# One group of paged decode attention issued after every query block of prompt attention

## The diff under test

`mla_sample` becomes a generator that yields after each group of pages. It is created before the head loop, advanced once after every query block, and run to its end behind the loop. The projection of the 16 sample columns, before the last column block of every head, is done for all heads ahead of the loop, and the tiles of both parts live at the same time.

```diff
--- before.py
+++ after.py
@@ -1128,17 +1128,39 @@
                     k.mm(bank[:, :], ckvT[:, rc, j * 128:(j + 1) * 128], wuv[:, rc, :], rc == 0, rc == 1, [ckvT, wuv], [bank])
                 k.cp("act" if j % 2 else "dve", V[:, j, :, 0:64], bank[:, :].rearrange("p (h d) -> p h d", h=8), [bank], [], accs=[V])
                 P.ps_release(bank)
-            QT = [k.tile(m2a, [96, NTOK], BF16, "QT") for _ in range(2)]
+            QT = [k.tile(m2a, [96, TP], BF16, "QT") for _ in range(2)]
             KT = [k.tile(m2a, [96, TP], BF16, "KT") for _ in range(2)]
             rt = [k.tile(m2a, [96, 512], F32, "ropet") for _ in range(2)]
             pT = [k.tile(m2a, [128, 4, 128], BF16, "pT") for _ in range(2)]
             rcp = k.tile(m2a, [128, 2], F32, "rcp")
             nblk = 0
+            csf = csfs[0]
+            k.load("sp", csf, csf[64:96, 0, 0:16], i["cos_fm"][:, TP:TP + 16])
+            k.load("sp", csf, csf[64:96, 1, 0:16], i["sin_fm"][:, TP:TP + 16], accs=True)
+            ba, bb = P.ps_alloc(), P.ps_alloc()
+            for h in range(8):
+                for kc in range(3):
+                    k.mm(ba[0:96, h * 16:(h + 1) * 16], wuq[:, kc, h * 96:(h + 1) * 96], cqT[:, kc, TP:TP + 16], kc == 0, kc == 2, [wuq, cqT], [ba])
+                for kc in range(3):
+                    k.mm(bb[0:96, h * 16:(h + 1) * 16], wqr[:, kc, h, :], cqT[:, kc, TP:TP + 16], kc == 0, kc == 2, [wqr, cqT], [bb])
+            k.cp("act", qn_s[:, :, :], ba[0:64, 0:128].rearrange("p (h t) -> p h t", h=8), [ba], [qn_s])
+            r_ = rt[0]
+            cos_b = csf[64:96, 0, 0:16].unsqueeze(1).to_broadcast([32, 8, 16])
+            sin_b = csf[64:96, 1, 0:16].unsqueeze(1).to_broadcast([32, 8, 16])
+            rv = r_[64:96, 0:128].rearrange("p (h t) -> p h t", h=8)
+            k.tt("dve", rv, ba[64:96, 0:128].rearrange("p (h t) -> p h t", h=8), cos_b, ALU.mult, [ba, csf], [r_])
+            k.tt("dve", qr_s[64:96, :, :], bb[64:96, 0:128].rearrange("p (h t) -> p h t", h=8), sin_b, ALU.mult, [bb, csf], [qr_s])
+            k.tt("pool", qr_s[64:96, :, :], qr_s[64:96, :, :], rv, ALU.add, [qr_s, r_], [qr_s])
+            P.ps_release(ba)
+            P.ps_release(bb)
+            nblk = 1
+            m2b = contextlib.ExitStack()
+            sgen = mla_sample(k, l, m2b, cqT, ckvT, krT, ckvs, wuk, wuv, qn_s, qr_s)
             BLK = 512
             for h in range(8):
                 qt, kt = QT[h % 2], KT[h % 2]
-                for c0 in range(0, NTOK, BLK):
-                    n = min(BLK, NTOK - c0)
+                for c0 in range(0, TP, BLK):
+                    n = min(BLK, TP - c0)
                     csf = csfs[nblk % 2]
                     nblk += 1
                     k.load("sp", csf, csf[64:96, 0, 0:n], i["cos_fm"][:, c0:c0 + n])
@@ -1155,8 +1177,6 @@
                     k.tt("pool", qt[64:96, c0:c0 + n], qt[64:96, c0:c0 + n], r_[64:96, 0:n], ALU.add, [qt, r_], [qt])
                     P.ps_release(ba)
                     P.ps_release(bb)
-                k.cp("pool", qn_s[:, h, :], qt[0:64, TP:TP + 16], [qt], [], accs=[qn_s])
-                k.cp("pool", qr_s[64:96, h, :], qt[64:96, TP:TP + 16], [qt], [], accs=[qr_s])
                 k.cp("pool", kt[64:96, :], krT[64:96, 0:TP], [krT], [kt])
                 for c0 in range(0, TP, BLK):
                     n = min(BLK, TP - c0)
@@ -1185,11 +1205,12 @@
                     P.op("dve", lambda e: e.reciprocal(rcp[:, 0:1], acc[:, 64:65]), reads=[acc.b], writes=[rcp.b])
                     k.ts("dve", o_all[:, qi, h * 64:(h + 1) * 64], acc[:, 0:64], rcp[:, 0:1], None, ALU.mult, None, [acc, rcp], [], accs=[o_all])
                     P.ps_release(acc)
+                    next(sgen, None)
+            for _ in sgen:
+                pass
             P.barrier()
+            m2b.close()
             m2a.close()
-            with contextlib.ExitStack() as m2b:
-                mla_sample(k, l, m2b, cqT, ckvT, krT, ckvs, wuk, wuv, qn_s, qr_s)
-                P.barrier()
             wg = k.tile(m2, [128, 8, 512], BF16, "wg")
             wo = k.tile(m2, [128, 4, 1024], BF16, "mwo")
             load_w_cast(k, wg, wg, i["w_in"][l][:, OFF["gate"]:OFF["gate"] + 512], 512)
@@ -1314,6 +1335,7 @@
             P.ps_release(sc)
             for pg in range(npg):
                 k.mm(acc[0:32, 0:257], PT_[:, pg, :], L4b[:, pg, :], g0 == 0 and pg == 0, False, [PT_, L4b], [acc])
+            yield
         sc = P.ps_alloc()
         ov = sc[0:16, 0:32].rearrange("p (h t) -> p h t", h=8)
         k.mm(ov, ckvT[:, 0, TP:TP + 16], qlat[:, 0, :, qs], True, False, [ckvT, qlat], [sc])
```

## What the kernel has to compute

```python
cq = rms_norm(mla_cq, mla_q_norm_w)
q = (cq @ mla_w_uq).reshape(nb, nt, MLA_HEADS, MLA_NOPE + MLA_ROPE)
q_nope, q_rope = q[..., :MLA_NOPE], rope(q[..., MLA_NOPE:], pos)
ckv = rms_norm(mla_ckv, mla_kv_norm_w)
kr = rope(mla_kr[:, :, None, :], pos)[:, :, 0]
q_lat = jnp.einsum('bthd,rhd->bthr', q_nope, mla_w_uk)
keys_lat = jnp.concatenate([past_lat.astype(x.dtype), ckv], axis=1)
keys_rope = jnp.concatenate([past_rope.astype(x.dtype), kr], axis=1)
o_lat = mla_attention(q_lat, q_rope, keys_lat, keys_rope, pos)   # causal softmax attention
o = jnp.einsum('bthr,rhd->bthd', o_lat, mla_w_uv).reshape(nb, nt, MLA_WIDTH)
```

## The kernel as it stood

| | |
|---|---|
| time, median of 3 runs | 11630.82 us (11622.69 to 11668.81) |
| profiled execution, its own time | 11656.08 us |
| span of its slowest core | 11654.5 us |
| busy: PE, PEld, DVE, ACT, POOL | 43%, 31%, 20%, 23%, 20% |
| chain that ended last: PE, ACT, issue, DVE, DMA, POOL | 34%, 16%, 16%, 13%, 8%, 7% |
| gathers, POOL DMA_INDIRECT | x1024, 969.1 us busy, 946 ns each |

### One profiled run, no edit

The page is one execution under the profiler, slowest core; times in us unless marked ns, Lnnn a source line. Parts: engine busy times, 40 slices in busy tenths (PEclk is TensorE's granted clock), DMA queues, the critical chain, the costliest instruction groups (busy, mean ns, idle before and its releaser), DMA issues.

```text
span 11654.5 us, 110294 instructions; the slowest of 8 cores (11581.2 to 11654.5 us)
## 1 busy us (share of the span) xinstructions
PE 5024.6 (43%) x35884; PEld 3665.9 (31%) x35884; DVE 2312.4 (20%) x5364; ACT 2711.0 (23%) x6181; POOL 2297.5 (20%) x2575
## 2 busy tenths in 40 slices
PE   0554324435554555554124542344455545555530
PEld 0333212223332444443013331122333334444420
DVE  2222212111111222221122221211111122222212
ACT  1322212222221222222122321122222222222210
POOL 3111111115552000000131111111355310000001
PEclk9666655555556566555556665655555566566555
DMA  3000260002224000001630005300122320000036
GB/s 84 24 15 18 20 18 14 7 10 80 81 81 105 8 11 11 8 11 11 35 67 15 19 15 16 28 6 6 42 81 81 90 63 11 8 11 11 8 11 66
DMA packets 392962, 381.25 MB, mean 33 GB/s; under 512 B 248176, under 2 KB 316080, under 8 KB 392400
## 3 DMA queue, kind: packets, MB, share of 16 engines
q1 hardware_dynamic: 301040, 188.68, 11.9%
q0 software_dynamic: 91360, 185.51, 6.7%
HBM read 319.43 MB, written 89.08 MB: 35 GB/s over the span
## 4 chain that ended last, share of the span: by engine, by line
PE 34%; ACT 16%; issue 16%; DVE 13%; DMA 8%; POOL 7%; SPq 4%; another core or an unknown queue 1%; DVEq 1%; ACTq 1%; POOLq 0%
PE psb L243 28%; PE psb L247 6%; SPq L291 3%; ACT pT L258 3%; ACT dec L258 2%; ACT latT L278 1%; ACT gjunk L258 1%; DVE gTm L262 1%; DVE gtmp L262 1%; DMA xs<-r_scratch 1%; SPq L287 1%; POOL hs L262 1%; ACT gX L278 1%; POOL pT L262 1%
## 5 line engine op out<-in xcount | busy, mean ns | idle before, releaser
L1225 POOL DMA_INDIRECT lat<-cache_cat,idxl x1024 | 969.1, 946 | 912.3 <-issue 482.0
L258 ACT ACTIVATE pT<-psb 128x512 bf16<-128x512 f32 (+3 forms) x640 | 341.1, 533 | 786.9 <-PE psb L243 786.9
L243 PE MATMUL psb<-V,pT 128*128 128x65 bf16 x2176 | 221.3, 234 | 683.5 <-ACT pT L258 348.2
L247 PE MATMUL psb<-ident_b,lat4b 128*128 128x128 bf16 x2048 | 260.3, 307 | 423.2 <-DVE lat4b L280 139.7
L243 PE MATMUL psb<-gX,gTT 128*128 128x128 f32 (+1 forms) x1552 | 350.4, 398 | 172.5 <-ACT gX L278 172.5
L243 PE MATMUL psb<-QT,KT 96*128 96x128 bf16 x2176 | 351.3, 307 | 158.0 <-ACT KT L278 158.0
L243 PEld LDWEIGHTS psb<-V,pT 128*128 128x128 bf16 x2176 | 137.4, 116 | 831.3 <-issue 831.3
L243 PE MATMUL psb<-gTm,gAT 128*128 128x128 f32 (+1 forms) x1552 | 372.5, 421 | 30.8 <-DVE gTm L262 29.7
L243 PEld LDWEIGHTS psb<-gX,gTT 128*128 128x128 f32 (+1 forms) x1552 | 304.2, 292 | 223.6 <-issue 223.6
L243 PE MATMUL psb<-pk_p,adtb 128*128 128x128 f32 x1024 | 262.1, 438 | 257.0 <-POOL adtb L280 257.0
L247 PEld LDWEIGHTS psb<-ident_b,lat4b 128*128 128x128 bf16 x2048 | 198.1, 139 | 533.3 <-issue 533.3
(11 more groups left out here) (343 smaller groups left out, 10986.6 us busy)
## 6 DMA issues: line engine op xcount, KB each, us to landing
r_scratch<-xs SPq DMA_DIRECT2D x32, 512.0 KB, 2.9
rt<-r_scratch SPq DMA_DIRECT2D x32, 512.0 KB, 3.3
r_scratch<-rt SPq DMA_DIRECT2D x32, 512.0 KB, 2.7
lat<-cache_cat,idxl POOLq DMA_INDIRECT x1024
mrt<-r_scratch SPq DMA_DIRECT2D x32, 512.0 KB, 3.4
r_scratch<-mrt SPq DMA_DIRECT2D x32, 512.0 KB, 2.7
grt<-r_scratch SPq DMA_DIRECT2D x32, 512.0 KB, 3.3
r_scratch<-grt SPq DMA_DIRECT2D x32, 512.0 KB, 2.7
```

Source lines behind the costliest of these rows:

```text
L243: self.P.op("pe", lambda e: e.matmul(out, lhsT, rhs, start=start, stop=stop), reads=[x.b for x in reads], writes=[x.b for x in writes])
L247: self.P.op("pe", lambda e: e.transpose(out, in_, ident), reads=[x.b for x in reads], writes=[x.b for x in writes])
L258: self.P.op("act", lambda e: e.activation(out, in_, func, **kw), reads=[x.b for x in reads], writes=[x.b for x in writes], accs=[x.b for x ...
L1225: P.dma("pool", lambda e: e.indirect_dma_start(out=out_l, out_offset=None, in_=cat2, in_offset=off), tl_.b, reads=[idxl.b], writes=[tl_.b] ...
```

## Forecast, written ahead of the run

Bound in turn by the prompt's chain and GpSimd's gathers; a group costs 14.4 us in place of 7.24, 7.2 us x 256, about 1840 us, less perhaps 40: 11631 + 1800, about 13430 us, between 13120 and 13720 us.

## Measured

Run time went up by 16.3%.

The changed kernel takes 13527.54 us (median of 9 runs, 13507.0 to 13587.64) against 11641.36 us for the kernel before, median of 10 runs: a ratio of 1.1625 with a 95% interval of 1.1605 to 1.1644. It is 1886 us slower.

A forecast was written before the change was run, and what follows sets the result against it.

The forecast's parts named there:

- one ring of waits: GpSimd's mask, ahead of a group's gathers, needs scores TensorE computes after the group before: no early gathers, 7.2 us x 256.
- The serial price of a group: Decode group without run-ahead, first gather to last products, read at the first group of the kernel before: 14.93 us.
- The overlap that is left: Only the query block's tail, from the mask's end to its products' end, hides under a group's gathers: 0.5 us.
- The parts that do not order the work: Sample columns projected once instead of once a head, and a barrier less: perhaps 40 us given back.
- The strongest way to the other side: GpSimd runs ahead, gathers hide some 500 us of prompt work a layer: about 10600 us; faster by over 0.5%: 0.04.

## Afterwards

### Why the prediction was right

**The main cause.** The changed kernel is slower because each group's four gathers stand behind a query block's causal mask, a multiply of 0.43 us, in GpSimd's order. The mask needs scores that TensorE computes only after the group before, so mask, gathers, casts, products and the next scores form one ring of waits. The prediction named this ring, and the runs bear it out. TensorE's idle time before the transposes of the gathered pages grew from 423.2 to 2495.5 us, 2072 us, beside a measured loss of 1886 us; 134 us of the difference came back before the later products of the same groups. With the gathers issued one group earlier, and a wait for the last of them ahead of a head's first work on GpSimd, the kernel took 0.9842 (0.9826 to 0.9859) of the time of the kernel before; with the mask on VectorE, 0.9846. Without advancing the generator in the loop it took 0.9978. With the gathers left behind the mask, but the second no longer waiting for the first to land, some 650 us went away.

**The serial price of a group.** The prediction took 14.93 us from the first, unhidden group of the kernel before, first gather to last product. In the changed kernel it is 14.75 us in one step (3013.63 to 3028.38) and 14.86 us in the median of all 256 groups. The first group of a stage had nothing in front of it to run ahead of; in the changed kernel that holds for every group, so the first one told the price of all.

**The overlap that is left.** This was the term that was mis-sized: 0.5 us of the query block's tail was to hide under the gathers. The mask ends at 3013.27, but the first gather starts 0.36 us later, and the tail's products end at 3013.69, so 0.06 us is hidden in this step. With that, a group costs 14.69 us in place of 7.24, 7.45 us x 256 = 1907 us, where the prediction had 7.2 us and about 1840 us; less the 26 us that came back with all of the decode part left behind the loop, 1881 us, beside 1886 measured. One step stands here for 256, and by the median price and the median hidden tail (0.11 us) the same sum is about 1900 us: that it comes within 5 us is luck.

**The parts that do not order the work.** Perhaps 40 us were to come back from the hoisted sample projection and the barrier; 26 us did (14 to 37 by the interval).

**The strongest way to the other side.** About 10600 us was given for gathers that run ahead, with some 500 us of the prompt's work hidden in each layer. They did run ahead with the mask on VectorE and with the gathers issued one group earlier, and the time was about 11460 us on the scale of 11641, some 90 us less a layer. So that figure was too hopeful. With the gathers issued one group earlier, a group still takes TensorE 6.46 us in a row (products of the query block done at 2211.03, next scores at 2217.49), nearly the 7.24 us that it cost in a stage of its own. Groups and query blocks follow each other on TensorE; each one still waits by itself for its own casts, copies and exponentials, and only the gathers are hidden. 7.24 - 6.46 = 0.78 us x 256 is 200 us by this one step, and about 180 was measured, the 26 us of the parts that do not order the work among them.

**The clock was not it.** Over the first layer's loop of the changed kernel, 1850 to 4200 us, the granted clock is 0.51, close to the lower of its two levels (1.2 of 2.4 GHz). In the kernel before it was 0.54 over the prompt's loop, 1878 to 2600 us, and 0.50 over the decode stage, 2610 to 3550 us. TensorE's busy time hardly changed (5028.2 us against 5024.6), so its work did not take longer. The mean of the span falls from about 0.59 to 0.58 because more of the span lies at about that level.

**What a gather's bar does not show.** The fourth gather's bar ends at 3020.67 us and the cast starts at 3022.57. The Trainium skill, "Perfetto Trace Analysis", section "DMA Instruction — SWDGE (GPSIMD)", says that such a bar ends when the last descriptor is written, not when the data has moved; the trace agrees, by 1.9 us. Whoever sums the bars alone (4 x 0.95 us) gets less than half of the 8.94 us from the first gather to the cast.

### What to carry to other kernels

When two streams of work are interleaved in program order, follow each engine's own queue: an operation of the one stream that waits late, put ahead of a load of the other on the same engine, takes away the run-ahead that the buffers were there for. Issue the loads of a piece one piece earlier, so that they do not stand behind a wait of the step that needs them; here that one move was worth 0.178 of the time of the kernel before. And count what can then overlap: here two dependent chains that alternate on one engine, whole pieces at a time, hid the loads but hardly each other.

### What the hardware showed that I had not expected

Between the mask's end and the first gather's start GpSimd needs 0.30 to 0.36 us with nothing to wait for in the profile, and 0.27 to 0.31 us between gathers that do not wait. A gather of 128 rows lands in 2.8 us (median of 1024 in the changed kernel). In the steps read, GpSimd's wait for a group's first one to land was 2.59 us in the interleaved loop, where 31 GB/s moved, and 2.65 us in the dense decode stage before, at 81 GB/s: the lower load brought hardly a faster landing.
